# An FFN phase on eight cores: residual additions and row scalings one to a step of channels, and down products that begin three steps later

## The edit

The four residual additions of panel q-1 stood together before the convolution of step 3; now one stands before the convolution of each of steps 3 to 6. The two row scalings stood together after step 9; now they follow steps 9 and 10. The two transposes with their evacuations move from steps 11 and 14 to steps 12 and 15. The down products began in step 4 with two, and went on with one a step; now steps 3 to 6 have none, steps 7 to 10 two each, and from step 11 on it is one a step as before. ACTT has eight tiles for six.

```diff
--- before.py
+++ after.py
@@ -1314,7 +1314,7 @@
             FCW = sb("FCW", [128, 44, 3]); FCB = sb("FCB", [128, 44])
             HTH = sb("HTH", [128, 8, NH], BF16)
             ACC = [sb("ACC%d" % i, [128, 2, 256]) for i in range(3)]
-            ACTT = [sb("ACTT%d" % i, [128, 256], BF16) for i in range(6)]
+            ACTT = [sb("ACTT%d" % i, [128, 256], BF16) for i in range(8)]
             MIXH = ACC[2][:, 0, 0:128].bitcast(BF16).rearrange("p (c n) -> p c n", c=8)
             XH = XD[2][0:NH, 0, :]
             ATH = XD[2][0:NH, 1, 0:512]
@@ -1447,7 +1447,7 @@
                             e.wait_ge(yd_ok, 4 * q)
                         for t in range(2):
                             for nh in range(2):
-                                ins = e.matmul(PY[t * 2 + nh][:], lhsT=ACTT[n % 6][:, t * 128:(t + 1) * 128], rhs=wdn(m)[:, nh * 512:(nh + 1) * 512], start=m == 0, stop=m == 21)
+                                ins = e.matmul(PY[t * 2 + nh][:], lhsT=ACTT[n % 8][:, t * 128:(t + 1) * 128], rhs=wdn(m)[:, nh * 512:(nh + 1) * 512], start=m == 0, stop=m == 21)
                         ins.then_inc(dn_mm, 1)
 
 
@@ -1481,17 +1481,17 @@
                                     an_tiles(q + 1)
                                 elif 3 <= m <= 6:
                                     wo_tile(q + 1, m - 3)
-                                elif m == 11:
+                                elif m == 12:
                                     h3_tiles(q + 1, 0)
-                                elif m == 14:
+                                elif m == 15:
                                     h3_tiles(q + 1, 1)
                             if m < 3:
                                 if q >= 1:
                                     down(q - 1, 19 + m)
-                            elif m == 4:
-                                down(q, 0)
-                                down(q, 1)
-                            elif m > 4:
+                            elif 7 <= m <= 10:
+                                down(q, 2 * m - 14)
+                                down(q, 2 * m - 13)
+                            elif m > 10:
                                 down(q, m - 3)
                     for m in range(19, 22):
                         down(NP - 1, m)
@@ -1586,10 +1586,9 @@
                         xv = XD[q % 3][:, t, nh * 512:(nh + 1) * 512]
                         e.tensor_tensor(out=xv, in0=PW[:], in1=xv, op=ALU.add).then_inc(x1_ok, 1)
 
-                    def row_norm(q):
+                    def row_norm(q, t):
                         e.wait_ge(hr_ok, q + 1)
-                        for t in range(2):
-                            e.tensor_scalar(out=HN3[:, t, :], in0=XD[q % 3][:, t, :], scalar1=ST3[:, 4 + t:5 + t], scalar2=None, op0=ALU.mult).then_inc(h3_ok, 1)
+                        e.tensor_scalar(out=HN3[:, t, :], in0=XD[q % 3][:, t, :], scalar1=ST3[:, 4 + t:5 + t], scalar2=None, op0=ALU.mult).then_inc(h3_ok, 1)
 
                     def h3_evac(q, r):
                         e.wait_ge(h3_tr, 2 * q + r + 1)
@@ -1613,12 +1612,11 @@
                             d.need(d.n - 1 + half)
                             e.scalar_tensor_tensor(out=ACC[k % 3][:, half, :], in0=PU[n % 3][:, 2:258], scalar=FCW[:, mm, 2:3], in1=ACC[k % 3][:, half, :], op0=ALU.mult, op1=ALU.add).then_inc(cv_ok if half else cg_ok, 1)
 
-                    def y_tiles(q):
+                    def y_tile(q, k):
                         e.wait_ge(dn_mm, 22 * (q + 1))
-                        for k in range(4):
-                            t, nh = k // 2, k % 2
-                            xv = XD[q % 3][:, t, nh * 512:(nh + 1) * 512]
-                            e.tensor_tensor(out=xv, in0=PY[k][:], in1=xv, op=ALU.add).then_inc(yd_ok, 1)
+                        t, nh = k // 2, k % 2
+                        xv = XD[q % 3][:, t, nh * 512:(nh + 1) * 512]
+                        e.tensor_tensor(out=xv, in0=PY[k][:], in1=xv, op=ALU.add).then_inc(yd_ok, 1)
 
                     e.tensor_reduce(out=RSA[:], in_=SSQ[:], axis=AX.X, op=ALU.add).then_inc(ra_ok, 1)
                     e.wait_ge(ra_ok, 2)
@@ -1641,27 +1639,29 @@
                         n = d.put(e.tensor_scalar(out=HTH[:, kc, :], in0=PHT[1][:, kc * NH:(kc + 1) * NH], scalar1=G2[:, kc:kc + 1], scalar2=SH2[:, kc:kc + 1], op0=ALU.mult, op1=ALU.add))
                     d.need(n)
                     e.tensor_scalar(out=HTH[:, :, 0:2], in0=HTH[:, :, 0:2], scalar1=FLG[:, 0:1], scalar2=None, op0=ALU.mult).then_inc(hx_ev, 1)
-                    row_norm(0)
+                    row_norm(0, 0)
+                    row_norm(0, 1)
                     h3_evac(0, 0)
                     h3_evac(0, 1)
                     e.wait_ge(fc_in, 32)
                     for q in range(NP):
                         for m in range(22):
-                            if m == 3 and q >= 1:
-                                y_tiles(q - 1)
+                            if 3 <= m <= 6 and q >= 1:
+                                y_tile(q - 1, m - 3)
                             conv(q, m)
                             if q + 1 < NP:
                                 if m == 0:
                                     attn_norm(q + 1)
                                 elif 3 <= m <= 6:
                                     x1_tile(q + 1, m - 3)
-                                elif m == 9:
-                                    row_norm(q + 1)
-                                elif m == 11:
+                                elif 9 <= m <= 10:
+                                    row_norm(q + 1, m - 9)
+                                elif m == 12:
                                     h3_evac(q + 1, 0)
-                                elif m == 14:
+                                elif m == 15:
                                     h3_evac(q + 1, 1)
-                    y_tiles(NP - 1)
+                    for k in range(4):
+                        y_tile(NP - 1, k)
 
                 @block.gpsimd
                 def _(e):
@@ -1680,9 +1680,9 @@
                             k = q * 22 + m
                             e.wait_ge(cv_ok, k + 1)
                             e.wait_ge(si_ok, k + 1)
-                            if k >= 6:
-                                e.wait_ge(dn_mm, k - 5)
-                            e.tensor_tensor(out=ACTT[k % 6][:], in0=ACC[k % 3][:, 0, :], in1=ACC[k % 3][:, 1, :], op=ALU.mult).then_inc(at_ok, 1)
+                            if k >= 8:
+                                e.wait_ge(dn_mm, k - 7)
+                            e.tensor_tensor(out=ACTT[k % 8][:], in0=ACC[k % 3][:, 0, :], in1=ACC[k % 3][:, 1, :], op=ALU.mult).then_inc(at_ok, 1)
                             if m == 3 and q >= 1 and q + 1 < NP:
                                 halo(q + 1)
     return nc
```

## The computation

```python
x = x + g1 * (mix @ w_out[l])

h2 = rmsnorm(x, norm2_g[l]) * (1.0 + sc2) + sh2
up = causal_dwconv(h2 @ w_up[l], ffn_conv_w[l], ffn_conv_b[l])   # width 3
gate, val = jnp.split(up, 2, axis=-1)
x = x + g2 * ((jax.nn.silu(gate) * val) @ w_down[l])
```

## Where the time went without the edit

| | us |
|---|---|
| median of three runs | 3438.76 |
| the profiled execution: time | 3436.75 |
| the profiled execution: span of the slowest core | 3435.2 |
| spans of the 8 cores | 3421.8 to 3435.2 |
| PE / ACT / DVE / POOL busy, share of the span | 85% / 69% / 47% / 18% |

### Profiler output for the unedited kernel

How to read it: one execution, slowest core, us unless ns; L and a number is a source line. 1 busy time by engine, 2 the same in 40 slices (tenths; PEclk the granted TensorE clock), 3 DMA queues, 4 the chain that set the end, 5 groups by cost and what they waited for, 6 DMA issues and landing times. The chain is left out here.

```text
span 3435.2 us, 81502 instructions; the slowest of 8 cores (3421.8 to 3435.2 us)
## 1 busy us (share of the span) xinstructions
PE 2919.2 (85%) x26151; PEld 1793.3 (52%) x26151; DVE 1624.1 (47%) x3842; ACT 2380.5 (69%) x4503; POOL 623.9 (18%) x830
## 2 busy tenths in 40 slices
PE   3576767676755999999999999979999999999998
PEld 1233333343333565665655556546666666666665
DVE  1366666666661222313112102246666666666665
ACT  0586877777754989989899999935554555545554
POOL 0113132323231010100111100012222222222222
PEclk8698888888886999999999999989999999999999
DMA  8312121212106141332425203111111111111100
GB/s 249 109 56 79 56 79 56 79 59 76 34 28 120 48 100 40 95 70 94 108 71 137 44 9 109 50 63 35 35 36 52 50 35 35 35 53 50 35 14 26
DMA packets 154612, 223.98 MB, mean 65 GB/s; under 512 B 11232, under 2 KB 118368, under 8 KB 152864
## 3 DMA queue, kind: packets, MB, share of 16 engines
q1 hardware_dynamic: 149856, 210.32, 21.0%
q0 software_dynamic: 4352, 8.46, 1.0%
HBM read 166.18 MB, written 52.58 MB: 64 GB/s over the span
## 5 line engine op out<-in xcount | busy, mean ns | idle before, releaser
L1190 ACT ACTIVATE PP<-SB 128x512 bf16<-128x512 f32 (+1 forms) x2208 | 1088.5, 762 | 62.7 <-PE SB L1133 42.3
L1531 ACT ACTIVATE ACC<-PU,FCB,FCW 128x256 f32<-128x256 f32 x704 | 394.8, 563 | 566.4 <-PE PU L1440 564.6
L1440 PE MATMUL PU<-HT,WUP 128*128 128x258 bf16 x5632 | 731.1, 274 | 45.9 <-DVE ACC L1614 37.5
L1440 PEld LDWEIGHTS PU<-HT,WUP 128*128 128x128 bf16 x5632 | 533.9, 98 | 259.0 <-issue 113.4
L1163 PEld LDWEIGHTS OB<-HEAD,PP 128*128 128x128 bf16 x8576 | 452.9, 99 | 348.3 <-issue 307.4
L1163 PE MATMUL OB<-HEAD,PP 128*128 128x65 bf16 x8576 | 629.8, 195 | 0.5 <-ACT PP L1190 0.2
L1133 PE MATMUL SB<-HEAD 96*128 96x256 bf16 x2048 | 567.5, 277 | 0.0
L1132 PE MATMUL SB<-HEAD 96*128 96x256 bf16 x2048 | 566.5, 277 | 0.4
L1609 DVE SCALAR_TENSOR_TENSOR ACC<-PU,FCW,ACC 128x256 f32<-128x256 f32 x704 | 336.4, 482 | 399.2 <-ACT ACC L1531 399.1
L1685 POOL TENSOR_TENSOR ACTT<-ACC 128x256 bf16<-128x256 f32 x352 | 256.4, 729 | 901.4 <-ACT ACC L1535 901.4
L1215 DVE RECIPROCAL RD<-OB 128x2 f32<-128x2 f32 x128 | 21.8, 170 | 794.4 <-PE OB L1163 690.5
(11 more groups left out here) (199 smaller groups left out, 3396.8 us busy)
## 6 DMA issues: line engine op xcount, KB each, us to landing
X<-xs SPq DMA_DIRECT2D x16, 2048.0 KB, 9.4
STG<-w_up SPq DMA_DIRECT2D x22, 1024.0 KB, 5.3
STG<-w_ada SPq DMA_DIRECT2D x16, 1024.0 KB, 7.6
XD<-xs SPq DMA_DIRECT2D x16, 1024.0 KB, 5.1
out<-XD SPq DMA_DIRECT2D x16, 1024.0 KB, 5.0
STG<-w_down SPq DMA_DIRECT2D x11, 1024.0 KB, 5.1
WIS<-w_in SPq DMA_DIRECT2D x8, 1280.0 KB, 14.6
WAS<-w_ada SPq DMA_DIRECT2D x4, 2048.0 KB, 14.7
```

The source lines that it names most:

```text
L1190: e.activation(out=PP[n % 5][:, 0:w], in_=SB[n % 4][:, 0:w], func=AF.Exp, scale=0.125).then_inc(p_ok, 1)
L1440: ins = e.matmul(PU[n % 3][:, 0:258], lhsT=WUP[:, kc, lo:lo + 128], rhs=HT3[q % 2][:, kc, :], start=kc == 0, stop=kc == 7)
L1531: e.activation(out=ACC[k % 3][:, half, :], in_=PU[n % 3][:, 0:256], func=AF.Identity, scale=FCW[:, mm, 0:1], bias=FCB[:, mm:mm + 1]).then_ ...
```

## Expected

TensorE was taken to bound phase 3. Steps 3 to 11 fall from 34.0 to 31.4 us, saving 2.6 us in each of 15 panels, 39 us; the last panel loses about 2: net 37 us, 3402 us, range 3386 to 3420.

## Measured

Faster: a run takes 1.4% less time than it did.

| | before | after |
|---|---|---|
| ratio of the times, with its 95% interval | 1 | 0.9863 (0.9834 to 0.9891) |
| time | 3438.2 us, median of four runs | about 3391 us by the ratio |
| the profiled execution: time / span, us | 3436.75 / 3435.2 | 3390.29 / 3388.8 |
| PE / ACT / DVE / POOL busy, share of the span | 85 / 69 / 47 / 18% | 86 / 70 / 48 / 18% |

What follows compares the result with a forecast made beforehand.

Steps and rivals of the forecast that it cites:

- three causes named for the wait in step 10: Phase 3, step 10: square sums and table loads hold ScalarE, row scalings hold VectorE; TensorE waits 1.41 us.
- the second down product in steps 7 to 10: Phase 3: it brings all eight steps to 3.51 us of work, more than the loop's 2.85 us needs.
- 8 x 3.51 + 2.85 + 0.4: Steps 3 to 11 after the change: eight steps of work, one at the loop's pace, a remaining wait; given as 31.4 us.
- the wait left in step 10: Step 10 after the change: wait shrinks from 1.41 to about 0.4 us, as two extra down products stand ahead of it.
- the loop from up product over the taps to the free PU tile: Steps of up and down products, 2.64 us of work: this loop sets their time, 2.85 us a step.
- the 0.5 estimated: Steps 3 to 6 before: an estimated 18.0 us, 17.5 of work and some wait behind the four additions.
- The last panel: No projection there; steps 3 to 6 run at the loop's 2.85 us with no down product, losing about 2 us.
- The feared way to slower: Projection tiles wait for the addition emptying the one PW tile: 4.5 us a panel, about 3467 us; slower by over 2% 0.03.

## Afterwards

### Why the prediction was right, and where its terms were off

The forecast was 3402 us, between 3386 and 3420, which is 37 us faster than before; the ratio says 47 us (37 to 57 by its interval), about 3391 us. Direction, place and main cause were right; one of three causes named for the wait in step 10 was wrong, and the sizes were too small.

- **The main cause is the second down product in steps 7 to 10.** The forecast was that it fills steps in which TensorE waits, while the projection fills steps 3 to 6 anyway. With the down products moved alone a panel took 69.70 us, for 72.37 before and 69.11 with the whole change: 2.67 of 3.26 us. No work was saved. TensorE had stood waiting in steps 8 to 11 for the PSUM tiles of the up products (PU), which ScalarE and VectorE gave back late, and down products that had stood in steps 4 to 6 now stand where it waited.
- **What TensorE waited for in step 10 was ScalarE**, held by a square sum and a table load, as forecast. With the logarithm and the exponential replaced by plain scalings, so that the table loads are gone, the old kernel's step 10 took 2.96 us for 4.22 and a panel 1.73 us less; with the change in place, taking the loads away brought 0.02 us.
- **The row scalings did not hold step 10**, though the forecast named them beside ScalarE. In the kernel before they start at 2745.65 us, after the product that waited (2745.48), and splitting them alone left its wait of 1.41 us as it was. They held step 11: splitting them alone brought 0.60 us a panel (0.51 on average), nearly all of it there, and 0.52 us of what they cost is a slowdown by GpSimd (last section). On top of the moved down products the split brings nothing that the steps show (step 11 takes 2.65 us, without its transposes, either way).
- **Spreading the four residual additions gives the rest**, 0.54 us in step 4 (4.05 us with the down products moved alone, 3.51 with the whole change). This is read from the step in which it falls; the additions were not spread alone.
- **The mis-sized terms of a panel.** For steps 3 to 11 the forecast had 34.0 us before and 31.4 after (its terms, 8 x 3.51 + 2.85 + 0.4, make 31.3), a gain of 2.6; measured were 34.2 and 31.0, a gain of 3.2. The largest miss is the wait left in step 10: 0.4 us were forecast and 0.04 measured. The forecast shows no working for the 0.4. From the rows: the late up product of the old step 10 started 8.15 us after step 8 began, and two dense steps with 8 matmuls behind them last 7.91 (2 x 3.51 + 0.89), which would leave 0.24. But the old step 8 had itself begun its second up product 0.19 us late; dense, it doesn't, and the taps of step 9 start 5.82 us after step 8 begins, for 6.01. That leaves 0.05. Step 11 was put at the pace of the loop from up product over the taps to the free PU tile, 2.85 us, and took 2.65: the step after a dense one finds its PU tile free. The old steps 3 and 4 lost 0.7 us beyond their work for the 0.5 estimated. Against that, step 3 still takes 3.71 us for the 3.51 forecast: step 2 holds one down product and lasts 2.65 us, less than the loop's 2.84, so that the second up product of step 3 comes 0.2 us late, as it did before the change.
- **The last panel** was to lose 2 us, because its steps 3 to 6 have no projection and run at the loop's pace without down products. That pace was right, 2.84 us each, and the loss was 1.2 to 1.3 us on six of the eight cores: from step 3 to the end 66.4 us before, 67.6 to 67.7 after. What was overlooked is the old kernel's price in the same place: without a projection product to make, TensorE waited 2.01 us in step 4 for the convolution behind the four additions. On two cores, the profiled one among them, the granted clock fell right after that wait; they took 68.0 and 68.1 us, so that the profiled core even gained 0.4. Of what the change does to the last panel, that part is luck.

The rows of the last panel on the profiled core before, step 4:

```profile
3372.22 1.06 PE L1440 MATMUL PU<-HT,WUP 128*128 128x258 bf16 x8 [2.01 <-DVE ACC L1614]
3373.12 3.26 PE L1450 MATMUL PY<-HEAD,ACTT 128*128 128x512 bf16 x8
```

The same rows on core 5 of the same execution, one of the six:

```profile
3365.14 1.06 PE L1440 MATMUL PU<-HT,WUP 128*128 128x258 bf16 x8 [2.00 <-DVE ACC L1614]
3366.04 1.89 PE L1450 MATMUL PY<-HEAD,ACTT 128*128 128x512 bf16 x8
```

And after, steps 4 to 6 (each row runs from the second half of one step into the next):

```profile
3325.04 1.95 PE L1440 MATMUL PU<-HT,WUP 128*128 128x258 bf16 x16 [0.89 <-DVE ACC L1613]
3327.88 1.95 PE L1440 MATMUL PU<-HT,WUP 128*128 128x258 bf16 x16 [0.89 <-DVE ACC L1613]
```

On the profiled cores the sum closes: 14 panels at 3.15 us are 44.2, the first panel gave 3.0, the last 0.4, together 47.6 us; phase 3, the stretch of these panels, began 1.1 us later in the profiled execution after, which leaves 46.5 us, and the spans differ by 46.4. The gain does not hang on the clock of that one core: core 6 of the kernel before, whose clock stayed, has the same span of 3435.2 us. The feared way to slower, projection products waiting for the one PSUM tile that they share, does not show: steps 4, 5 and 6 take 3.51 us, the work in them. What eight ACTT tiles for six bring by themselves was not tried; the additions were not spread without the later down products either, since a down product in step 4 waits for all four of them.

### What to carry to other kernels

Where an in-order engine waits in known steps of a loop for a helper that is late (here by table loads), independent work of its own from steps that are full anyway is worth most right there; once it covers the lateness, shortening the helper brings nothing. Take step lengths from the starts of successive steps and compare them with the sum of the work, since idle columns miss gaps inside pipelined rows (31.6 of 46 us here). And price both sides of every special panel: the last one was charged 2 us for its new gaps and not credited with its old one, and lost 1.2 to 1.3.

### What the runs showed of the hardware that had not been expected

**A row scaling slowed by GpSimd.** The scaling (L1592, L1591 after) has rows of unequal mean. Groups of VectorE by line and form, from 2300 to 3300 us, kernel before:

```profile
L1592 DVE TENSOR_SCALAR HN<-XD,ST 128x1024 bf16<-128x1024 f32 x28 | 26.9, 1004 | 0.0
```

changed kernel:

```profile
L1591 DVE TENSOR_SCALAR HN<-XD,ST 128x1024 bf16<-128x1024 f32 x30 | 22.3, 744 | 0.0
```

In the kernel before without table loads the mean is 747 ns. In the kernel before the durations run from 743 to 1267 ns. The pair of a panel and the GpSimd product beside it, in the timeline:

```profile
2745.65 1.92 DVE L1592 TENSOR_SCALAR HN<-XD,ST 128x1024 bf16<-128x1024 f32 x2
...
2746.29 0.73 POOL L1685 TENSOR_TENSOR ACTT<-ACC 128x256 bf16<-128x256 f32 x1 [4.92 <-ACT ACC L1535]
```

The first scaling takes 0.74 us; the second begins at 2746.30, 0.01 us after the product, and ends at 2747.57, which makes it the slow one. It is the same in every panel that prepares another. Where the scalings fall clear of the product, or are all but over when it begins (0.1 us of overlap), as in the other two kernels, all take about 745 ns. The Trainium skill, in "SBUF — State Buffer", section "Who interferes with whom", says that a `tensor_scalar` in a two-port mode and a GpSimd instruction exclude each other, and that the one issued first holds the ports for the whole instruction. The trace agrees that the one that begins second suffers, with 1267 for 745 ns; that it is shut out for the whole of the product is not shown, for it loses 0.52 us beside a product of 0.73, nor does the trace tell in which mode the scaling ran. It is no part of the gain of the moved down products: with these moved alone the mean stays at 1003 ns. But it is what step 11 lost to the second table load: without the loads the product comes earlier, the two scalings take 1.41 us for 1.92, and step 11 falls by the same 0.51 us.

**A switch of table.** The load takes 1.28 us, and starts 0.13 us after the end of the instruction before it (2741.29 + 0.19 to 2741.61); the next instruction starts 0.01 us after the load. The Trainium skill, in "ScalarE: Activation LUTs", section "What ACT_TABLE_LOAD costs", gives about 1283 ns for the load, which agrees, and about 1380 ns more for a drain, for which this trace leaves no room.

**The clock at one wait.** In the last panel before, TensorE waits 2.00 to 2.01 us in step 4 on all eight cores. On two of them the granted clock falls right after that wait, on six it stays at 1.00. A stretch of 5 us behind it on the profiled core (from:to us, length, busy time of each engine, granted clock, DMA); its 0.66 is a mean over parts at either level (2.4 GHz is 1.00, 1.2 GHz half of it):

```profile
3372.00:3377.00 5.00, 4.78 (x21) 2.54 (x22) 2.13 (x6) 0.87 (x2) 0.72 (x1) 0.66 0.50 197
```

The eight down matmuls there took 3.26 us, for 1.89 on core 5, and the two cores took about 1.7 us longer from step 3 to the end than the six (68.0 and 68.1 for 66.4). With the down products moved alone the clock fell after the same wait on all eight cores. So the length of the wait does not decide it alone; what does is not shown. In the changed kernel the four waits of 0.89 us in the same panel left the clock at 1.00 on every core.
